# An early signal at the openings, LN2's chain one block later, and the up block's low part on GpSimd

**Trace summary.** The page is one execution under the profiler, slowest core; times in us unless marked ns, Lnnn a source line. Parts: engine busy times, 40 slices in busy tenths (PEclk is TensorE's granted clock), DMA queues, the critical chain, the costliest instruction groups (busy, mean ns, idle before and its releaser), DMA issues.

```text
span 1597.5 us, 25970 instructions
## 1 busy us (share of the span) xinstructions
PE 1583.5 (99%) x10319; PEld 1421.4 (89%) x10319; DVE 1036.4 (65%) x1470; ACT 794.5 (50%) x1355; POOL 533.7 (33%) x329
## 2 busy tenths in 40 slices
PE   9999999999999999999999999999999999999999
PEld 7989989998888888889898989998768989898998
DVE  5946749567565777556945848667863593584962
ACT  4534536557445465446543526557474353352641
POOL 3150322355563453133150231444333314033142
PEclk9999999999999999999999999999999999999999
DMA  7332333352221444232243343361113224334332
GB/s 206 103 109 82 112 99 114 111 148 77 68 74 58 125 140 145 66 80 80 80 119 93 93 119 106 106 165 40 43 37 80 80 80 119 93 95 117 106 106 80
DMA packets 296067, 157.92 MB, mean 99 GB/s; under 512 B 5266, under 2 KB 292619, under 8 KB 295947
## 3 DMA queue, kind: packets, MB, share of 16 engines
q1 hardware_dynamic: 295946, 156.26, 34.4%
HBM read 154.14 MB, written 2.10 MB: 98 GB/s over the span
## 4 chain that ended last, share of the span: by engine, by line
PE 91%; DVE 5%; ACT 2%; issue 1%; DMA 0%; POOL 0%; SPq 0%; DVEq 0%; POOLq 0%
PE bank L2741 11%; PE bank L2745 10%; PE bank L2742 10%; PE bank L615 10%; PE bank L616 10%; PE bank L619 10%; PE bank L2631 2%; PE bank L2635 2%; PE bank L2632 2%; PE bank L659 2%; PE bank L658 2%; PE bank L663 2%; PE bank L3214 2%; PE bank L644 1%; PE bank L638 1%
## 5 line engine op out<-in xcount | busy, mean ns | idle before, releaser
L519 POOL TENSOR_TENSOR wlo<-wraw,whi 128x1024 fp32r<-128x1024 f32 (+1 forms) x121 | 287.3, 2380 | 364.1 <-ACT whi L514 364.1
L514 ACT CAST whi<-wraw 128x1024 fp32r<-128x1024 f32 (+1 forms) x268 | 274.8, 1029 | 210.9 <-PE bank L619 81.8
L1727 POOL TENSOR_TENSOR hid<-hval,hid 128x512 fp32r<-128x512 f32 x54 | 104.6, 1937 | 512.0 <-ACT hid L1345 512.0
L519 DVE TENSOR_TENSOR wlo<-wraw,whi 128x1024 fp32r<-128x1024 f32 (+1 forms) x147 | 186.2, 1270 | 33.3 <-ACT whi L514 26.2
L1857 DVE SCALAR_TENSOR_TENSOR res<-res,bank 128x512 f32<-128x512 f32 x78 | 52.6, 684 | 215.7 <-PE bank L619 124.3
L615 PE MATMUL bank<-ahi,whi 128*128 128x512 f32 x430 | 171.7, 399 | 0.0
L616 PE MATMUL bank<-alo,whi 128*128 128x512 f32 x430 | 167.7, 390 | 0.0
L615 PE MATMUL bank<-hid,whi 128*128 128x512 f32 x316 | 123.3, 390 | 0.0
L616 PE MATMUL bank<-hid,whi 128*128 128x512 f32 x316 | 123.0, 389 | 0.0
L2741 PE MATMUL bank<-turned_hi,wsum_hi 128*128 128x256 f32 x432 | 104.4, 279 | 4.0 <-ACT bank L1326 4.0
L619 PE MATMUL bank<-ahi,wlo 128*128 128x512 f32 x430 | 107.6, 389 | 0.0
(11 more groups left out here) (433 smaller groups left out, 4208.6 us busy)
## 6 DMA issues: line engine op xcount, KB each, us to landing
wraw<-in_ffn_w_gate SPq DMA_DIRECT2D x42, 512.0 KB, 3.9
wraw<-in_ffn_w_up SPq DMA_DIRECT2D x42, 512.0 KB, 4.6
wraw<-in_ffn_w_down SPq DMA_DIRECT2D x32, 512.0 KB, 4.5
wraw<-in_w_in SPq DMA_DIRECT2D x30, 512.0 KB, 3.9
wraw<-in_w_gate SPq DMA_DIRECT2D x21, 512.0 KB, 3.9
wraw<-in_w_up SPq DMA_DIRECT2D x21, 512.0 KB, 4.3
wraw<-in_w_out SPq DMA_DIRECT2D x16, 512.0 KB, 4.4
wraw<-in_w_down SPq DMA_DIRECT2D x16, 512.0 KB, 4.5
```

What stands on the lines that cost most here:

```text
L514: eng.copy(high_of(b)[:, 0:n], raw_of(b)[:, 0:n]).then_inc(hi_ready, 1)
L519: eng.tensor_tensor(low_of(b)[:, 0:n], raw_of(b)[:, 0:n], high_of(b)[:, 0:n], ALU.subtract).then_inc(LO[b][0], 1)
L1727: pool.tensor_tensor(hlo[:, p.m, :], hval[:, p.tile % 2, :], hhi[:, p.m, :], ALU.subtract).then_inc(hidden_ready, 1)
```

**Timings so far.**

- median of 3 runs: 1599.38 us (1598.76 to 1599.71)
- profiled execution: 1599.34 us, span 1597.5 us
- PE busy: 1583.5 us (99%), granted clock full in all 40 slices
- DVE, ACT, POOL busy: 1036.4 us (65%), 794.5 us (50%), 533.7 us (33%)
- DVE busy in the stretch 250 to 300 us (pairs only): 47.31 of 50.00 us
- POOL busy in that stretch: 13.35 us
- low part of a 128x1024 block, mean: 1270 ns on DVE (x147, some of them shorter blocks), 2380 ns on POOL (x121)
- chain that ended last: PE 91%, DVE 5%, ACT 2%, issue 1%

**Task.**

```python
def _swiglu(x, w_gate, w_up, w_down):                       # D_MODEL 1024, D_FF 2816
    return (jax.nn.silu(x @ w_gate) * (x @ w_up)) @ w_down

def first_block(x, mem, ...):
    h = _layer_norm(ALPHA * x + 0.5 * _swiglu(x, ffn1...), ln1_g, ln1_b)
    mix = _token_mixers(h, w_in, ...)                       # gated recurrence and spatial gating
    h = _layer_norm(ALPHA * h + mix, ln2_g, ln2_b)          # "LN2"
    xa = _memory_cross_attention(h, mem, ...)               # keys "mk", values "mv", queries "xq"
    h = _layer_norm(ALPHA * h + xa, ln3_g, ln3_b)
    return _layer_norm(ALPHA * h + 0.5 * _swiglu(h, ffn2...), ln4_g, ln4_b)

def second_block(x, ...):                                   # rms norms, self attention and pooling
    ...
    h = rmsnorm(x, norm2_g)
    return x + (silu(h @ w_gate) * (h @ w_up)) @ w_down     # D_FF_2 2816
```

**Modification.** At an opening ScalarE sends a signal once the first product is there, ahead of its copy, and TensorE waits for that signal, not for the copy, before the seventh product; the sixth and the second product still wait for the copy. LN2's variance goes to step m = 2 on VectorE (it was 1) and its square and rstd to m = 3 on ScalarE (it was 2). The low part of every pair's up block is made by GpSimd, where VectorE made it; GpSimd waits for the pair's last sum of weights (s4) first. The sums' low parts, the gate block's low part and all products are as before.

```diff
--- before.py
+++ after.py
@@ -331,6 +331,7 @@
                     PAIRS[ph.name, m] = Pair(len(PAIRS), f, ph, m)
         PAIR_LIST = list(PAIRS.values())
         PAIR_BLOCKS = {b for p in PAIR_LIST for b in (p.gate, p.up)}
+        POOL_UPS = {p.up for p in PAIR_LIST}
 
         SECOND_DOWN = {phases[f"f{f}_down{part}"].base + 1 for f in (1, 2, 3) for part in range(len(PARTS))}
 
@@ -345,7 +346,7 @@
         early_ready = [sem(f"early_ready{i}") for i in range(2)]
         raw_quarter = [sem(f"raw_quarter{i}") for i in range(3)]
         hi_quarter = sem("hi_quarter_then_hi_of_sums")
-        lo_quarter = sem("lo_quarter_by_pool"), sem("lo_quarter_by_dve_then_lo_of_sums")
+        lo_quarter = sem("lo_quarter_by_pool_then_first_products_seen"), sem("lo_quarter_by_dve_then_lo_of_sums")
         lo_pool = sem("lo_by_pool")
         lo_dve = sem("lo_by_dve")
         block_done = sem("block_done")
@@ -420,6 +421,8 @@
         DVE_SPLITS = ("out", "mk", "mv", "xq", "xo", "in2", "out2")
 
         def lo_owner(b):
+            if b in POOL_UPS:
+                return POOL
             if b in PAIR_BLOCKS or b in SECOND_DOWN:
                 return DVE
             if 0 <= b - phases["in2"].base < 4:
@@ -579,7 +582,7 @@
         def pool_weights(eng, b):
             if b >= len(blocks):
                 return
-            if lo_owner(b) == POOL:
+            if lo_owner(b) == POOL and b not in POOL_UPS:
                 split_lo(eng, b)
 
         def dve_weights(eng, b):
@@ -755,6 +758,11 @@
                 yield "fifth", p.n
                 if p.n + 1 < len(PAIR_LIST) and p.n + 1 not in OPENING:
                     yield "first", p.n + 1
+
+        OPENED = [p.n for p in PAIR_LIST if p.n in OPENING]
+
+        def opened(p):
+            return lo_quarter[0], 3 + OPENED.index(p.n) + 1
 
         def copy_order():
             for p in PAIR_LIST:
@@ -1296,7 +1304,7 @@
 
             def second_norm(m):
 
-                if m == 2:
+                if m == 3:
                     act.wait_ge(stat_mean, 1)
                     act.activation(var[:, 0, :], mean_of("ln2"), ACT.Square).then_inc(mean_sq, 1)
                     act.wait_ge(var_ready, 1)
@@ -1319,6 +1327,10 @@
             def fourth_sum_hi(p):
                 act.wait_ge(*sums.of("s4", p))
                 act.copy(p.high[:, S4], p.raw[:, S4]).then_inc(sums_hi.sem, 1)
+
+            def see_first(p):
+                act.wait_ge(*products.of("first", p))
+                act.sem_inc(opened(p)[0], 1)
 
             def copy_first(p):
                 act.wait_ge(*products.of("first", p))
@@ -1395,6 +1407,7 @@
                             turned_high(first_pair(ph), (T3, T1))
                         if j == 4:
                             turned_high(first_pair(ph), (T2, T4))
+                    see_first(first_pair(ph))
                     copy_first(first_pair(ph))
                     for m in range(first, PARTS[part]):
                         fast_pair(pair_of(ph, m), pair_of(ph, m - 1), pair_of(ph, m + 1), down)
@@ -1722,6 +1735,11 @@
                 for k in range(1, KD - 1):
                     add_square(1, k)
 
+            def up_low(p):
+                if lo_owner(p.up) == POOL:
+                    pool.wait_ge(*sums.of("s4", p))
+                    split_lo(pool, p.up)
+
             def fast_hidden_lo(p):
                 pool.wait_ge(hidden_hi, p.tile + 1)
                 pool.tensor_tensor(hlo[:, p.m, :], hval[:, p.tile % 2, :], hhi[:, p.m, :], ALU.subtract).then_inc(hidden_ready, 1)
@@ -1733,8 +1751,12 @@
                     for j in range(2 * first):
                         if j or ph.base == 0 or part:
                             lo_stream(ph, j)
+                    if part == 0:
+                        up_low(first_pair(ph))
                     for m in range(first, PARTS[part] - 2):
+                        up_low(pair_of(ph, m + 1))
                         fast_hidden_lo(pair_of(ph, m))
+                    up_low(pair_of(ph, PARTS[part] - 1))
                     pool_weights(pool, down.base)
                     fast_hidden_lo(pair_of(ph, PARTS[part] - 2))
                     pool_weights(pool, down.base + 2)
@@ -1745,6 +1767,8 @@
                         return
                     for j in range(KD):
                         lo_stream(ph, j)
+                    if part + 1 < len(PARTS):
+                        up_low(first_pair(phases[f"{name}_up{part + 1}"]))
 
 
             link(pool.memset(small[:, S_EPS5:S_EPS5 + 1], LN_EPS))
@@ -1874,7 +1898,7 @@
                     dve.wait_ge(normed, k + 1)
                     dve.tensor_tensor(alo[:, k, :], res[:, k, :], ahi[:, k, :], ALU.subtract).then_inc(act_dve, 1)
 
-                if m == 1:
+                if m == 2:
                     dve.wait_ge(stat_sq, 1)
                     dve.wait_ge(mean_sq, 1)
                     link(dve.tensor_tensor(var[:, 1, :], square_mean_of("ln2"), var[:, 0, :], ALU.subtract))
@@ -2079,7 +2103,8 @@
                 split_lo(dve, p.gate)
 
             def sums_low(p):
-                split_lo(dve, p.up)
+                if lo_owner(p.up) == DVE:
+                    split_lo(dve, p.up)
                 dve.wait_ge(*sums_hi.of("s23", p))
                 dve.tensor_tensor(p.low[:, S23], p.raw[:, S23], p.high[:, S23], ALU.subtract).then_inc(sums_lo.sem, 1)
                 dve.wait_ge(*sums_hi.of("s4", p))
@@ -2797,7 +2822,7 @@
             def fast_pair(p, opens, nxt):
                 if opens:
                     multiply_first(p)
-                    pe.wait_ge(*copies.of("first", p))
+                    pe.wait_ge(*opened(p))
                     multiply_seventh(p)
                     multiply_sixth(p)
                     multiply_second(p)
```

**Effect.** Change in run time: +1.4%.

The kernel became slower: 1622.99 us median of 4 runs (1622.19 to 1623.85) against 1599.49 us for the one before (4 runs), a ratio of 1.0143 with a 95% interval of 1.0132 to 1.0155. The forecast was 1595.5 us, at most 1601 us. The profiled execution has a span of 1621.3 us (before: 1597.5), with the full granted clock in all 40 slices.

A forecast was written before the change was run, and what follows sets the result against it. TensorE, busy for 1583.5 of 1597.5 us, was taken to set the time. Openings 3.0, LN2's chain 0.8 and waits for VectorE's low part 0.1 sum to 3.9 us saved: 1595.5 us predicted, between 1593.8 and 1601.

The forecast's parts named there:

- what the two engines do to each other: VectorE and GpSimd don't run side by side on SBUF operands: 1.14 us of VectorE's exchanged for 2.38 us shut out.
- when GpSimd starts: In each pair, GpSimd starts the up block's low part behind the gate block's, over two PSUM-reading operations (about 1.5 us).
- The picture forecast: In a pair, GpSimd's operation overlaps VectorE's two PSUM operations, which aren't shut out; VectorE's loop stays at 9.2 to 9.5 us.
- The strongest way to the other side: GpSimd gets in ahead of the gate block's low part; VectorE's loop 10.7 us, kernel 1640 us; slower by over 0.2%: 0.20.
- The openings: At nine openings TensorE no longer waits for ScalarE's copy: about 0.33 us off each, 3.0 us.
- LN2's chain: One block later, it no longer stands ahead of the keys' low part, for which TensorE waited once: 0.8 us.
- the two waits for a low part by VectorE: TensorE's two waits, 1.1 us in all, may go or stay; counted as 0.1 us gained.

**Why the prediction was wrong.**

**The main cause.** The up block's low part on GpSimd takes 2.4 us in which VectorE can't run an operation with both inputs in SBUF. In GpSimd's queue it stands behind the hidden tile's low part, which is ready late, and so it starts at the end of a pair and runs into the start of the next, just when VectorE begins the sums that open its longest chain: four sums, then the gate block's low part, which TensorE needs 5.0 us into the pair. Behind that VectorE makes the next hidden tile, and only its low part lets GpSimd go on to the next up block's: the queue had closed a ring over the two engines and ScalarE, 10.56 us long with GpSimd's 2.4 us in it, while TensorE's own work in a pair takes 9.52 us. The first sum took 2.35 us in place of 0.69, the gate block's low part was done 5.8 us into the pair (4.2 us before), and TensorE stood until then: 10.56 us per steady pair for 9.52. The nine up phases together grew by 23.9 us in the profiled execution, which is all of the 23.5 us by which the median rose. With the low part put back on VectorE alone the kernel took 1598.57 us (ratio to the kernel before 0.9988); with the same work left on GpSimd but ahead of the hidden tile's low part in its queue, 1599.41 us (0.9997). With GpSimd's queue as in the change, but only half of the up block's low part on GpSimd, the operation was 0.66 us shorter, the pair too (9.90 us), and the kernel took 1605.03 us (1.0027).

**Right: what the two engines do to each other.** The prediction read from the trace that GpSimd and VectorE take turns by whole operations when both read SBUF, and that VectorE's operations with an input in PSUM are not held. The traces show both: in the kernel with the other order a PSUM operation took its 0.69 us beside GpSimd, while a two-input SBUF operation started 0.8 us before GpSimd's end took 1.86 us for 1.22. The Trainium skill says the same on its page "SBUF — State Buffer", section "Who interferes with whom": a VectorE instruction with two SBUF inputs contends with a GpSimd instruction that reads SBUF, and one with at most one SBUF input, outside the two-port modes, doesn't; the traces agree, with 2.35 us for 0.69 and 0.69 us unchanged. By the section "SBUF: two separate sides" of the same page of the Trainium skill whichever starts first has the ports for its whole instruction; here too the trace agrees, since the sum released 0.59 us after GpSimd's start waited out all of the rest.

**The step that failed: when GpSimd starts.** The prediction had it start behind the gate block's low part, as soon as the last sum is there, over the two PSUM operations. It took the semaphores for the whole condition and left out the queue. In the diff the up block's low part of a pair follows the hidden low part of the tile two pairs back, and that one waits for ScalarE's copy of a hidden tile which VectorE finishes only after the gate block's low part. GpSimd, with 6.5 us of idle time per pair, stood before that wait while the last sum had long been made. In the kernel before one could see it: the hidden low part started 6.9 us into the pair (256.78 us, the pair began at 249.88), so that whatever follows it had to start near 9 us and end in the next pair. The picture forecast, with a loop of 9.2 to 9.5 us, came only when the order was changed: then GpSimd's operation stood over the two PSUM operations and a pair took 9.52 us.

**The strongest way to the other side was near, for another reason.** It had GpSimd get in ahead of the gate block's low part and VectorE's own queue grow to 10.7 us. GpSimd got in ahead of the sums, and the loop of 10.56 us went over GpSimd and ScalarE, while VectorE had 1.71 us to spare in it; that the two figures lie so close is luck. A slower kernel had been given a chance of 0.20, and this case 1640 us, at 1.2 us in each of 35 pairs; it cost 1.04 us in 27, and the last, shorter pairs of each phase gave some of it back.

**The openings and LN2's chain: right in place, smaller in time.** In the changed kernel the wait for the copy is gone from TensorE's list. Its timeline at one opening, in the kernel before and then in the changed one:

```profile
139.06 0.63 PE L2745 MATMUL bank<-ahi,wlo 128*128 128x256 f32 x4
140.14 0.39 PE L2741 MATMUL bank<-turned_hi,wsum_hi 128*128 128x256 f32 x1 [0.45 <-ACT bank L1326]
...
139.94 0.63 PE L2770 MATMUL bank<-ahi,wlo 128*128 128x256 f32 x4
140.67 0.39 PE L2766 MATMUL bank<-turned_hi,wsum_hi 128*128 128x256 f32 x1
```

The next product starts 0.73 us after the first of four matmuls, before 1.08 us: 0.35 us less, which over nine openings alike is 3.1 us, as forecast (3.0). LN2's chain gave 0.4 us and not the 0.8 forecast, since one shorter wait at the keys stayed. The forecast counted 0.1 us for the two waits for a low part by VectorE; they fell by 0.2 us with that work on VectorE, but behind the shorter openings came two new waits, for the sums' low part: 0.5 us with the up block's low part on VectorE, 2.5 and 2.6 us with it on GpSimd in either order. The rest of the change, without the move to GpSimd, took 2.9 us off TensorE's idle time (14.0 to 11.1 us) and was worth about 1.9 us by the ratio (0.3 to 3.4 us), where 3.9 us were forecast. In the profiled execution the gain was eaten by a phase in which TensorE issued its matmuls 0.118 us apart in place of 0.113, 2.5 us; whether the shorter stop at the openings makes that more frequent, or whether it merely comes and goes (the kernel before varied by 4 us as well), was not tried and stays open.

**What to carry to other kernels.**

Before work is given to an idle engine, write down its queue and not only its semaphores: the new operation starts after whatever stands ahead of it, and an engine that is 60% idle may be idle because it stands before a wait. Where two engines shut each other out by whole operations, place the long one over operations of the other that don't contend, and keep it away from the head of the other's longest chain. Then compare the end of that chain with the moment at which the bounding engine needs it: here 0.8 us of slack were there, and 1.7 us were spent. And follow the chain until it comes back to where it began: if the new operation lies in a ring that is longer than the bounding engine's own loop, the ring sets the pace, even where each of its engines has idle time.

**What the hardware showed beyond what was expected.**

A stream of 256-column matmuls ran at one of two spacings, at a full granted clock in both: 0.113 us from start to start (9.52 us for a pair's 84) in most phases, 0.118 us (9.90 us) through a whole up phase of the profiled run with the low part back on VectorE. In a window of 60 us there the trace counts 512 matmuls where the kernel before has 531. That kernel's row stands first:

```profile
970.00:1030.00 60.00, 60.00 (x531) 59.96 (x530) 52.54 (x57) 36.26 (x69) 17.01 (x8) 1.00 0.37 107
...
970.00:1030.00 60.00, 60.00 (x512) 60.00 (x511) 51.45 (x56) 34.16 (x65) 16.11 (x8) 1.00 0.37 106
```

The columns are the window, its length, and the busy time with the number of instructions of PE, PEld (TensorE's weight loads), DVE, ACT and POOL; then the granted clock, the DMA share and GB/s. PE counts as busy for all 60.00 us and yet gets through 4% less. No wait shows it; only the starts do. With the other order of GpSimd's queue one short up phase ran so as well (26.85 us for 25.84), and with half of the low part on GpSimd three of the nine; in the kernel before none did. The cause stays open.

At the start of an up phase's first pairs the moved operation also cost something in either order: VectorE's low part of two sums took 3.4 us there for 1.22, and TensorE waited 1.3 us for it in two of the phases.
